# Moving the key multiplies one weight split earlier in GpSimd's order

## What was changed

The place of each multiply in GpSimd's order moves ahead by one job. For a head whose exponential stands behind job j, the multiply of side 0 stood behind the low split of job j-1 and now stands behind that of job j-2; that of side 1 moves from job j to job j-1.

```diff
-        match_after = {j - 1 + side: (h, side) for j, h in exp_after.items() for side in range(2)}
+        match_after = {j - 2 + side: (h, side) for j, h in exp_after.items() for side in range(2)}
```

## The program it belongs to

```python
def peer_ffn(xn, w_q, sub_keys, u_tab, v_tab):
    q = (xn @ w_q).reshape(bsz, t, P_HEADS, 2, P_QDIM // 2)
    s = jnp.einsum('bthcd,ckd->bthck', q, sub_keys).astype(jnp.float32)
    sv, si = lax.top_k(s, P_TOPK)
    cand = (sv[..., 0, :, None] + sv[..., 1, None, :]).reshape(bsz, t, P_HEADS, P_TOPK * P_TOPK)
    cand_id = (si[..., 0, :, None] * N_KEYS + si[..., 1, None, :]).reshape(bsz, t, P_HEADS, P_TOPK * P_TOPK)
    top_s, top_pos = lax.top_k(cand, P_TOPK)
    eid = jnp.take_along_axis(cand_id, top_pos, axis=-1)
    gate = jax.nn.softmax(top_s, axis=-1).astype(xn.dtype)
...
        hid = jnp.einsum('td,ted->te', xb, u_tab[eb])
        return jnp.einsum('te,ted->td', jax.nn.gelu(hid, approximate=False) * gb, v_tab[eb])
```

## Baseline

| | |
|---|---|
| timed runs, us | 2609.84, 2610.26, 2628.26 (median 2610.26) |
| the profiled execution, us | 2628.26 (span 2626.3) |
| TensorE multiplies (PE), busy | 2450.3 us, 93% of the span |
| TensorE weight loads (PEld), busy | 2387.2 us, 91% |
| VectorE (DVE), busy | 1523.4 us, 58% |
| ScalarE (ACT), busy | 950.8 us, 36% |
| GpSimd (POOL), busy | 642.7 us, 24% |

### Profiler output for the unedited kernel

How to read it: one execution, slowest core, us unless ns; L and a number is a source line. 1 busy time by engine, 2 the same in 40 slices (tenths; PEclk the granted TensorE clock), 3 DMA queues, 4 the chain that set the end, 5 groups by cost and what they waited for, 6 DMA issues and landing times. The chain is left out here.

```text
span 2626.3 us, 50323 instructions
## 1 busy us (share of the span) xinstructions
PE 2450.3 (93%) x20078; PEld 2387.2 (91%) x20078; DVE 1523.4 (58%) x2792; ACT 950.8 (36%) x1802; POOL 642.7 (24%) x314
## 2 busy tenths in 40 slices
PE   7986888878999998999989999999999999999997
PEld 6985777778999998888889999999999999999997
DVE  4344455532698985877745445445545545777774
ACT  4234334322333335888732222223223222222221
POOL 2433244422345543111131122112112210000000
PEclk9997788859999999999989999999999999999999
DMA  4321000012233332666662323233233232455451
GB/s 177 122 102 55 26 26 14 2 67 85 83 108 105 108 116 82 189 187 191 196 219 91 103 104 112 101 110 116 92 109 106 103 104 93 170 172 177 167 177 41
DMA packets 162461, 296.02 MB, mean 113 GB/s; under 512 B 11873, under 2 KB 99233, under 8 KB 158121
## 3 DMA queue, kind: packets, MB, share of 16 engines
q1 hardware_dynamic: 162344, 294.38, 33.7%
HBM read 230.03 MB, written 64.31 MB: 112 GB/s over the span
## 5 line engine op out<-in xcount | busy, mean ns | idle before, releaser
L123 PE MATMUL banks<-w_high,v_low 128*128 128x288 f32 x2048 | 604.3, 295 | 0.0
L121 PE MATMUL banks<-w_high,v_high 128*128 128x288 f32 x2048 | 603.7, 295 | 0.4
L122 PE MATMUL banks<-w_low,v_high 128*128 128x288 f32 x2048 | 603.0, 294 | 0.0
L121 PE MATMUL banks<-res_hi,u_high 128*128 128x288 f32 x1440 | 428.0, 297 | 11.0 <-ACTq L2097 11.0
L123 PE MATMUL banks<-res_hi,u_low 128*128 128x288 f32 x1440 | 425.3, 295 | 0.0
L122 PE MATMUL banks<-res_lo,u_high 128*128 128x288 f32 x1440 | 425.0, 295 | 0.0
L121 PEld LDWEIGHTS banks<-w_high,v_high 128*128 128x128 f32 x2048 | 384.1, 188 | 3.7 <-DVE w_low L2067 3.7
L123 PEld LDWEIGHTS banks<-w_high,v_low 128*128 128x128 f32 x2048 | 384.2, 188 | 0.0
L122 PEld LDWEIGHTS banks<-w_low,v_high 128*128 128x128 f32 x2048 | 384.1, 188 | 0.0
L2091 DVE TENSOR_TENSOR res_x<-banks,res_x 128x288 f32<-128x288 f32 x512 | 225.3, 455 | 267.0 <-PE banks L123 267.0
L1713 POOL TENSOR_TENSOR u_low<-u_raw,u_high 128x1024 fp32r<-128x1024 f32 x72 | 183.8, 2554 | 705.7 <-ACT u_high L1709 705.7
(11 more groups left out here) (338 smaller groups left out, 4339.0 us busy)
## 6 DMA issues: line engine op xcount, KB each, us to landing
v_raw<-arg_v SPq DMA_DIRECT2D x128, 512.0 KB, 3.8
scratch_gates<-gate_stage SPq DMA_DIRECT2D x18, 2048.0 KB, 9.3
u_raw<-arg_u SPq DMA_DIRECT2D x36, 1024.0 KB, 6.2
gates_in<-scratch_gates SPq DMA_DIRECT2D x32, 1152.0 KB, 7.1
q_raw<-arg_u SPq DMA_DIRECT2D x38, 512.0 KB, 3.6
scratch_hidden<-gelu_ahead SPq DMA_DIRECT2D x56, 288.0 KB, 2.4
gelu_out<-scratch_hidden SPq DMA_DIRECT2D x56, 288.0 KB, 2.9
in_raw<-arg_w_in SPq DMA_DIRECT2D x25, 512.0 KB, 3.8
```

Of the source, the lines that this page charges most:

```text
L121: pe.matmul(out, ah, bh, start=first, stop=False)
L122: pe.matmul(out, ah, bl, start=False, stop=False)
L123: return pe.matmul(out, al, bh, start=False, stop=last)
```

## Measured

The edit cost 1.4% of the run time.

| | before | after |
|---|---|---|
| timed runs, us, median | 2609.84 (2609.61 to 2628.26, 5 runs) | 2652.03 (2646.86 to 2655.84, 5 runs) |
| ratio to before, 95% interval | | 1.0137 [1.011, 1.0165] |
| profiled execution, us (span) | 2628.26 (2626.3) | 2649.54 (2647.6) |
| routing stage: from the second low split after the norm to the last one, us | 341.5 | 378.3 |
| last low split of the stage to the end of the span, us | 1613.3 | 1613.4 |

A forecast was written before the change was run, and what follows sets the result against it. The prediction took TensorE to bound the routing stage and summed 22 us for heads 1 to 6, 2 for the first and last heads and 7 for the clock to 31 us: 2641 us, range 2628 to 2655.

The forecast's parts named there:

- What bounds the stage: Routing stage: TensorE, busy 41.00 of 41.00 us per head; GpSimd counts only where it delays a weight tile's low half.
- The size of the pause: Heads 1 to 6: the weight tile is ready at 750.7, wanted at about 747.1, so TensorE stands 3.7 us.
- The return of the lag: Heads 1 to 6: the exponential pacing VectorE waits for TensorE's jobs, so the lag returns every head, 22 us.
- the rival in the forecast: VectorE, relieved of GpSimd's splits, brings its matches forward 3.7 us; time stays at 2610 us; within 1% had 0.30.
- The first and last heads: Routing stage, first and last heads, with looser spacing: about 2 us of loss.
- The clock: After most TensorE pauses the granted clock falls to 0.50, losing another 1 to 2.5 us each; counted as 7 us.

The follow-up runs named there:

- the pause of about 1.5 us shown above: Only the multiply of side 1 moved, against the kernel before; six TensorE pauses of 1.54 to 1.56 us; measured 2626.23 us, 1.0038 of before.

## Afterwards

### Why the prediction came close

The forecast was 31 us over before; the medians differ by 42 us and the routing stage grew by 36.7 us in the profile. The main cause of the outcome: with the first key multiply standing ahead of a weight split in GpSimd's order, TensorE waits 3.77 us for the low half of that weight tile in six of the eight heads, 22.6 us in all, and the granted clock, which falls to half in each of these pauses or just after it, adds about 14 us.

**What bounds the stage.** The forecast said TensorE, busy 41.00 of 41.00 us in a head's period, so that a GpSimd operation counts only through the weight tile it delays. The trace after the change has exactly that wait, and with only the first side's multiply moved the stage took 378.5 us, that of the full change 378.3.

**The size of the pause.** The forecast was 3.7 us, with 1.3 us saved because VectorE's rank operation no longer runs beside a split of GpSimd. That operation went from 1.54 to 0.20 us, and the pause is 3.77. Here the page "SBUF — State Buffer" of the Trainium skill, section "SBUF: two separate sides", bears on the rows: it says that VectorE and GpSimd share one pair of ports as an exclusive lock, and that a GpSimd operation and a VectorE operation in a 2-port mode, or with two SBUF inputs, block each other for the whole instruction of the one that starts first. The trace before fits that: the rank operation started within the split of 741.06 to 743.46 and ended only as the split did, at about 743.5. That this operation, which has one input, runs in such a mode is not shown by a run here.

**The return of the lag.** The forecast was that VectorE can't catch up, as the exponential it needs for the next head hangs on TensorE's jobs. With the exponential placed one job earlier and nothing else altered, TensorE's waits vanished and the kernel took 2610.71 us, 0.9991 of before. This is also what became of the rival in the forecast, VectorE coming forward by the whole 3.7 us: in the change it came forward by the 1.3 us of its rank operation only and then stood 9.6 to 11.1 us for the exponential in heads 1 to 6; with the exponential one job earlier it did come forward, and the loss was gone.

**The first and last heads.** The forecast gave them 2 us. They cost next to nothing: in the trace after the change TensorE's multiplies have six waits for a split, one in each of heads 1 to 6, and around the late tile of the last head (1017 to 1019) TensorE is busy 1.88 of 2 us.

**The clock: the step that was mis-sized.** The forecast had the clock fall in most of the pauses, at 1 to 2.5 us each, and counted 7 us. It fell with all six and cost 14.1 us by the stage's length less the waits, 2.4 us for each on average. By the time that TensorE worked at half clock after each pause, 2.9 to 6.2 us, it was between 1.4 and 3.1 us. With the pauses filled by 26 unused multiplies, so that TensorE waits for the same late tile without standing, the clock stayed at 1.00, and the stage gave back 12.5 us. The difference is the likelihood and the length: the forecast leaned on one pause of the trace before, where half clock lasted 3.2 us after the restart (1029.66 to 1032.8), and discounted it for pauses that might go unpunished. The same trace holds a longer one, ahead of the routing stage: TensorE stood from 643.0 to 651.1, and half clock lasted 6.2 us after the restart, which is 3.1 us lost. The page "TensorE: Matmul & The Clock Gate" of the Trainium skill, section "HAM oscillation — how this bites in real kernels", describes waits that return with every tile of a loop and pay the fall of the clock each time rather than once. The six pauses here agree, with 3.77 us of standing in each and 2.4 us of clock on average.

**What stays open.** The medians differ by 42.2 us and the means of all timed runs by 35.8 us; the stage accounts for 36.7. So a further cost of the change is not shown, and what lifts the median is not traced: single executions differ ahead of the routing stage by more than that (its second split started at 671.50 in the profile before and at 655.91 in the one after), and the interval of the ratio, 1.011 to 1.0165, is 29 to 43 us. Nor does a run here show why half clock lasted 6.2 us after one pause and 2.9 us after another of the same length.

### What to carry to other kernels

In an engine that runs its instructions in order, an operation with slack must not stand ahead of one that feeds the bounding engine if its own input arrives late; look at what releases it, then at what stands behind it. Whether such a lag is paid once or in every round is decided by what the late producer itself waits for: follow that loop around, and moving one of its links (here an exponential, by one job) can free it again. Price a pause of TensorE with the clock it loses afterwards: here 3.77 us of waiting cost 6.1 us, while 1.6 us cost little more than itself.

### What the runs showed of the hardware

Two lengths of pause stand side by side in otherwise equal code. Pauses of 3.77 us brought the granted clock to 0.50 six times out of six, for some six us in the one shown (from between 733 and 734 to between 740 and 741), and TensorE did 6 multiplies in a microsecond instead of 10. In the pause of about 1.5 us shown above it stayed at 1.00. Between those lengths nothing was tried. Multiplies whose result nobody reads held the clock up as well as useful ones, and the kernel that ran 26 of them in each of six heads was 12.8 us faster than one that stood still.
